# The first two products of a token half joined into one matmul of 512 columns, in the dense blocks of a two-layer transformer step

**Trace summary.** One profiled execution on the slowest core, in us unless ns is written; L12 is line 12 of the kernel. 1 busy time (PEld: TensorE's weight loads), 2 busy tenths in 40 slices (PEclk: granted clock), 3 DMA queues, 4 the chain that ended last, 5 costly groups with the idle time before them and its releaser, 6 DMA issues. The chain is left out here.

```text
span 1768.8 us, 37807 instructions
## 1 busy us (share of the span) xinstructions
PE 1634.7 (92%) x14970; PEld 1491.4 (84%) x14970; DVE 599.0 (34%) x1212; ACT 575.9 (33%) x1142; POOL 722.0 (41%) x503
## 2 busy tenths in 40 slices
PE   6998889698899888999999999998979999999997
PEld 6998677476666688999999998987659999999996
DVE  2111011555455648111111147136548411111114
ACT  3221001355454436422322224126434531222313
POOL 6641231344255457634344336412137644434420
PEclk9998899699999999999999999998989999999998
DMA  8336885264454543533333322324223333233201
GB/s 211 98 84 168 271 272 171 75 186 150 138 162 149 151 132 120 167 119 108 108 120 93 87 61 73 86 83 155 60 77 115 105 110 89 85 90 103 80 22 49
DMA packets 297288, 211.56 MB, mean 120 GB/s; under 512 B 34149, under 2 KB 290329, under 8 KB 296601
## 3 DMA queue, kind: packets, MB, share of 16 engines
q1 hardware_dynamic: 279000, 175.69, 33.4%
q0 software_dynamic: 7552, 20.06, 3.6%
q10 hardware_dynamic: 10560, 13.41, 2.8%
HBM read 199.02 MB, written 18.42 MB: 123 GB/s over the span
## 5 line engine op out<-in xcount | busy, mean ns | idle before, releaser
L1648 POOL TENSOR_TENSOR w_low_t<-w_raw,w_high_t 128x1024 fp32r<-128x1024 f32 (+1 forms) x130 | 306.5, 2366 | 334.2 <-ACT w_high_t L1753 334.2
L1733 PE MATMUL ps<-x_high,w_high_t 128*128 128x256 f32 (+1 forms) x1488 | 425.8, 286 | 18.0 <-POOL w_low_t L1648 15.7
L1735 PE MATMUL ps<-x_high,w_low_t 128*128 128x256 f32 (+1 forms) x1488 | 422.0, 284 | 0.0
L1734 PE MATMUL ps<-x_low,w_high_t 128*128 128x256 f32 (+1 forms) x1488 | 421.2, 283 | 0.0
L1733 PEld LDWEIGHTS ps<-x_high,w_high_t 128*128 128x128 f32 x1488 | 282.3, 190 | 20.8 <-POOL w_low_t L1648 16.4
L1734 PEld LDWEIGHTS ps<-x_low,w_high_t 128*128 128x128 f32 x1488 | 282.5, 190 | 0.2
L1735 PEld LDWEIGHTS ps<-x_high,w_low_t 128*128 128x128 f32 x1488 | 282.4, 190 | 0.0
L1753 ACT CAST w_high_t<-w_raw 128x1024 fp32r<-128x1024 f32 (+1 forms) x130 | 131.9, 1024 | 154.5 <-PE ps L1735 126.1
L1875 DVE TENSOR_TENSOR h_t<-silu_t,ps 128x256 f32<-128x256 f32 (+1 forms) x88 | 37.4, 425 | 364.9 <-PE ps L1735 358.3
L1733 PE MATMUL ps<-hid_high,w_high_t 128*128 128x264 f32 (+1 forms) x542 | 153.6, 283 | 0.0
L1735 PE MATMUL ps<-hid_high,w_low_t 128*128 128x264 f32 (+1 forms) x542 | 153.2, 283 | 0.0
(11 more groups left out here) (373 smaller groups left out, 3216.2 us busy)
## 6 DMA issues: line engine op xcount, KB each, us to landing
w_raw<-in_ffn_w_gu SPq DMA_DIRECT2D x88, 512.0 KB, 3.8
pages<-in_cache_slc SPq DMA_DIRECT2D x192, 128.0 KB
rows<-in_cache_cmp SPq DMA_DIRECT2D x123, 128.0 KB, 5.0
w_raw<-in_ffn_w_down SPq DMA_DIRECT2D x32, 448.0 KB, 3.4
w_raw<-in_gla_w_in SPq DMA_DIRECT2D x24, 512.0 KB, 3.7
rows<-in_cache_cmp ACTq DMA_DIRECT2D x70, 128.0 KB, 5.7
pages<-in_cache_slc POOLq DMA_DIRECT2D x64, 128.0 KB, 2.8
w_raw<-in_ffn_w_down SPq DMA_DIRECT2D x16, 512.0 KB, 3.7
```

The lines of the kernel that those rows point to most:

```text
L1648: nc.gpsimd.tensor_tensor(low(u)[:, 0:k], raw[:, u % RAW, 0:k], high(u)[:, 0:k].bitcast(F32), ALU.subtract).then_inc(low_done, 1)
L1733: nc.tensor.matmul(psum(i), high(u)[:, k, :], a[0][:, at, c], start=(k == 0), stop=False)
L1734: nc.tensor.matmul(psum(i), high(u)[:, k, :], a[1][:, at, c], start=False, stop=False)
L1735: ins = nc.tensor.matmul(psum(i), low(u)[:, k, :], a[0][:, at, c], start=False, stop=(k == t.kc - 1))
```

**Starting point.**

| | before |
|---|---|
| time, median of 3 runs | 1774.41 us (1772.95 to 1775.4) |
| span of the profiled execution | 1768.8 us |
| TensorE matmul busy | 1634.7 us, 92% |
| TensorE weight load busy | 1491.4 us, 84% |
| VectorE busy | 599.0 us, 34% |
| ScalarE busy | 575.9 us, 33% |
| GpSimd busy | 722.0 us, 41% |
| mean granted TensorE clock | 0.959 |

**Reference program.**

```python
yp = layer_norm(DN_ALPHA * yp + mp, ln_g[i, 0], ln_b[i, 0])
...
yp = layer_norm(DN_ALPHA * yp + swiglu(yp, ffn_w_gu[i], ffn_w_down[i]), ln_g[i, 1], ln_b[i, 1])
```

**Modification.** The two products with high weights of a first-half pass become one matmul: its moving operand is a view of both parts of the activations (2 x 256 columns), its result fills all 512 columns of the bank, and the product with low weights is added to the second 256 of them. What takes a first-half result must add the bank's two halves, which a VectorE `tensor_reduce` over a view of the bank does. For a gate pass ScalarE's SiLU then reads that sum from SBUF and no longer the bank; for an up pass and a residual pass VectorE makes the sum into a new buffer (`whole`) and goes on from there. Second-half passes stay as they were. The ring of split weights goes from 9 slots to 8. The two parts of the activations are allocated as one tensor. `LAST_ROWS`, `rows_of` and `G_SPLIT` are other names for the values used before.

```diff
+FOLD = 256
+SPLIT = ((0, FOLD), (FOLD, NTOK))
-RAW, RING, AHEAD, BEGUN = 4, 9, 2, 2
+RAW, RING, AHEAD, BEGUN = 4, 8, 2, 2
...
+def folded_product(nc, bank, high, low, parts, k, n, at=None):
+
+    at = k if at is None else at
+    nc.tensor.matmul(bank[:, 0:2 * FOLD].rearrange("p (a n) -> p a n", a=2), high, parts[2][:, :, at, 0:FOLD],
+                     start=(k == 0), stop=False)
+    return nc.tensor.matmul(bank[:, FOLD:2 * FOLD], low, parts[0][:, at, 0:FOLD], start=False, stop=(k == n - 1))
...
+        whole = sb("whole", [P, 2, FOLD])
...
+        def both_parts(i):
+
+            return ps[:, (i + begun) % STAT, 0:2 * FOLD].rearrange("p (a n) -> p n a", a=2)
...
+                    if hf == 0:
+                        ins = folded_product(nc, ps[:, (i + begun) % STAT], high(u)[:, k, :], low(u)[:, k, :], a, k, t.kc, at)
+                        continue
...
+                if passes[i][1] == 0:
+                    act.wait_ge(gate_sum, gates_folded(i))
+                    nc.scalar.activation(sg[:, g % 4, 0:w], sg[:, g % 4, 0:w], ACT.Silu).then_inc(silu_done, 1)
+                    return
...
-                if t.what == "up":
+                if t.what == "gate" and hf == 0:
+                    g = walk.gates[i]
+                    made(dve, i)
+                    if g >= 4:
+                        dve.wait_ge(hl_done, g - 3)
+                    nc.vector.tensor_reduce(sg[:, g % 4, 0:w], both_parts(i), AX.X, ALU.add).then_inc(gate_sum, 1)
+                elif t.what == "up":
                     j = walk.ups[i]
+                    up = psum(i)
+                    if hf == 0:
+                        made(dve, i)
+                        up = whole[:, 0]
+                        if walk.others[i]:
+                            dve.wait_ge(out_done, walk.others[i])
+                        after(nc.vector.tensor_reduce(up, both_parts(i), AX.X, ALU.add))
...
-                    nc.vector.tensor_copy(t.dst[:, t.m, c], psum(i)).then_inc(out_done, 1)
+                    if hf == 0:
+                        nc.vector.tensor_reduce(t.dst[:, t.m, c], both_parts(i), AX.X, ALU.add).then_inc(out_done, 1)
+                    else:
+                        nc.vector.tensor_copy(t.dst[:, t.m, c], psum(i)).then_inc(out_done, 1)
...
+                    add = psum(i)
+                    if hf == 0:
+                        add = whole[:, 1]
+                        if walk.others[i]:
+                            dve.wait_ge(out_done, walk.others[i])
+                        after(nc.vector.tensor_reduce(add, both_parts(i), AX.X, ALU.add))
...
+        x_parts = top.enter_context(nc.sbuf_tensor("x_parts", [P, 2, KT, NTOK], F32R))
+        X = [x_parts[:, part] for part in range(2)] + [x_parts]
```

More of the change, by code:

```diff
@@ L1444 @@
 Final = namedtuple("Final", "y gain shift sums mean var std")
-SPLIT = ((0, 256), (256, NTOK))
-RAW, RING, AHEAD, BEGUN = 4, 9, 2, 2
+FOLD = 256
+SPLIT = ((0, FOLD), (FOLD, NTOK))
+G_SPLIT = ((0, 256), (256, NTOK))
+LAST_ROWS = tuple((t * P, t * P + n) for t, n in enumerate(ROWS))
+RAW, RING, AHEAD, BEGUN = 4, 8, 2, 2
 STAT = 6
@@ L1542, in phase_trunk @@
         own_high, own_low = sb("w_high", [P, RING - AHEAD, KT, P], F32R), sb("w_low", [P, RING - AHEAD, KT, P], F32R)
[L1543 to L1546, removed]
+        sq = sb("ln_sq", [P, KT, NTOK - FOLD])
+        total = sb("ln_sum", [P, 2, NTOK - FOLD])
+        sd = sb("ln_sd", [P, NTOK - FOLD])
+        sg, h = sb("silu", [P, 4, NTOK - FOLD]), sb("h", [P, 4, NTOK - FOLD])
+        whole = sb("whole", [P, 2, FOLD])
         high_done, low_done, mm_done = sem("w_high"), sem("w_low"), sem("mm")
         silu_done, out_done, hh_done, hl_done = sem("silu"), sem("out"), sem("h_high"), sem("h_low")
-        dve_own = sem("dve_own")
+        dve_own, gate_sum = sem("dve_own"), sem("gate_sum")
         sum_done, mean_done, centred, squared, folded, var_done, std_done, scaled, normed, xh_done, xl_done = (
@@ L1591, in y_bank, with rows_of, gates_folded @@
             return (6, 6, 6, 0, 2)[t] + f
+        def rows_of(t):
+            return LAST_ROWS[t][1] - LAST_ROWS[t][0]
         def psum(i):
             return ps[:, (i + begun) % STAT, 0:width(passes[i][1])]
+        def both_parts(i):
+            return ps[:, (i + begun) % STAT, 0:2 * FOLD].rearrange("p (a n) -> p n a", a=2)
+        def gates_folded(i):
+            return sum(walk.kind[j] == "gate" and passes[j][1] == 0 for j in range(i + 1))
         def made(eng, i):
@@ L1695, in turn @@
                     for k in range(4):
-                        ins = nc.tensor.transpose(ps[0:ROWS[t], y_bank(t, f), k * P:(k + 1) * P],
-                                                  xT[:, 4 * f + k, t * P:t * P + ROWS[t]], cst["ident"][:])
+                        ins = nc.tensor.transpose(ps[0:rows_of(t), y_bank(t, f), k * P:(k + 1) * P],
+                                                  xT[:, 4 * f + k, slice(*LAST_ROWS[t])], cst["ident"][:])
                     ins.then_inc(tr_done, 1)
@@ L1773, in turned @@
             def turned(t):
-                r = slice(0, ROWS[t])
+                r = slice(0, rows_of(t))
                 if t == 2:
@@ L1874, in _ @@
                         dve.wait_ge(hl_done, j - 3)
-                    nc.vector.tensor_tensor(h[:, j % 4, 0:w], sg[:, j % 4, 0:w], psum(i), ALU.mult).then_inc(out_done, 1)
+                    nc.vector.tensor_tensor(h[:, j % 4, 0:w], sg[:, j % 4, 0:w], up, ALU.mult).then_inc(out_done, 1)
                     dve.wait_ge(hh_done, j + 1)
@@ L1884, in _ @@
                     x = xT[:, t.m, c]
+                    add = psum(i)
[4 more added lines that the diff above has]
+                        after(nc.vector.tensor_reduce(add, both_parts(i), AX.X, ALU.add))
                     if t.first:
-                        ins = nc.vector.scalar_tensor_tensor(out=x, in0=x, scalar=ALPHA, in1=psum(i), op0=ALU.mult,
+                        ins = nc.vector.scalar_tensor_tensor(out=x, in0=x, scalar=ALPHA, in1=add, op0=ALU.mult,
                                                              op1=ALU.add)
                     else:
-                        ins = nc.vector.tensor_tensor(x, x, psum(i), ALU.add)
+                        ins = nc.vector.tensor_tensor(x, x, add, ALU.add)
                     ins.then_inc(out_done, 1)
@@ L2088, in width @@
         def width(i):
-            lo, hi = SPLIT[PASSES[i][1]]
+            lo, hi = G_SPLIT[PASSES[i][1]]
             return hi - lo
@@ L2179, in project @@
                 split(pe, u)
-                c = slice(*SPLIT[hf])
+                c = slice(*G_SPLIT[hf])
                 out = ps[:, i % 2, 0:width(i)]
@@ L2313, in next_pass @@
                 pe.wait_ge(st_done, 8 * (len(KV) - 1) + 2 * (u + 1))
-                c = slice(*SPLIT[0])
-                out = ps[:, BEGUN + u, 0:c.stop]
                 for kk in range(KT):
-                    nc.tensor.matmul(out, cst["w_high"][:, u, kk, :], X[0][:, kk, c], start=(kk == 0), stop=False)
-                    nc.tensor.matmul(out, cst["w_high"][:, u, kk, :], X[1][:, kk, c], start=False, stop=False)
-                    ins = nc.tensor.matmul(out, cst["w_low"][:, u, kk, :], X[0][:, kk, c], start=False, stop=(kk == KT - 1))
+                    ins = folded_product(nc, ps[:, BEGUN + u], cst["w_high"][:, u, kk, :], cst["w_low"][:, u, kk, :], X, kk, KT)
                 ins.then_inc(cst["pre_mm"], 1)
@@ L2373, in _ @@
                         act.wait_ge(mm_done, n + 1)
-                        nc.scalar.copy(r[:, u, slice(*SPLIT[hf])], ps[:, n % 2, 0:width(n)]).then_inc(r_act, 1)
+                        nc.scalar.copy(r[:, u, slice(*G_SPLIT[hf])], ps[:, n % 2, 0:width(n)]).then_inc(r_act, 1)
                     if hf == 1 and u + AHEAD < NR:
@@ L2504, in _ @@
                     dve.wait_ge(mm_done, n + 1)
-                    nc.vector.tensor_copy(r[:, u, slice(*SPLIT[hf])], ps[:, n % 2, 0:width(n)]).then_inc(r_dve, 1)
+                    nc.vector.tensor_copy(r[:, u, slice(*G_SPLIT[hf])], ps[:, n % 2, 0:width(n)]).then_inc(r_dve, 1)
                 elif kind == "logsig":
@@ L2698, in build @@
         S["x_at"] = nc.sbuf_base
-        X = [top.enter_context(nc.sbuf_tensor("x_" + n, [P, KT, NTOK], F32R)) for n in ("high", "low")]
+        x_parts = top.enter_context(nc.sbuf_tensor("x_parts", [P, 2, KT, NTOK], F32R))
+        X = [x_parts[:, part] for part in range(2)] + [x_parts]
         Wo = io["nsa_w_out"][0].rearrange("(j a r d) n -> a d j r n", j=2, a=2, r=R)
@@ L2751, in build @@
         cst["w_low_rank"] = nc.alloc_sbuf_tensor_at("w_low_rank", [P, KT, 32], F32, offset=T["o_at"] - NTOK * 4)
-        H = [nc.alloc_sbuf_tensor_at("hid_" + n, [P, KT, NTOK], F32R, offset=wide_at + i * KT * NTOK * 4)
-             for i, n in enumerate(("high", "low"))]
+        h_parts = nc.alloc_sbuf_tensor_at("hid_parts", [P, 2, KT, NTOK], F32R, offset=wide_at)
+        H = [h_parts[:, part] for part in range(2)] + [h_parts]
```

**Forecast.** TensorE was taken to bound the dense blocks: near 1,300 matmuls fewer at 12 ns save 15.6 us, less about 7 us for VectorE's sums at the norms and the shorter ring, so 9 us gained: 1765 us, range 1757 to 1775.

**After the run.** About level: a run takes 0.23% less time than it did.

| | before | after |
|---|---|---|
| time, median of 9 runs each | 1774.41 us (1772.09 to 1776.86) | 1770.09 us (1766.21 to 1772.45) |
| ratio after to before, 95% interval | | 0.9977 [0.9968, 0.9985] |
| span of the profiled execution | 1768.8 us | 1764.5 us |
| matmuls in the trace | 14970 | 13658 |
| mean granted TensorE clock | 0.959 | 0.959 |

The change gains 4.3 us (2.7 to 5.7 us by the interval). The forecast was 1765 us, a gain of 9 us: the time lies within its range of 1757 to 1775 us, but the gain is 4.3 us where 9 were forecast.

What follows compares the result with a forecast made beforehand.

Steps and rivals of the forecast that it cites:

- the saving per joined matmul: First-half passes of the dense blocks: one matmul of every three goes, near 1,300 at 12 ns each, 15.6 us off TensorE.
- the price of a column: TensorE's dense matmuls: eight more columns cost 3 ns, 0.37 ns a column, so 256 columns take at most 107 ns.
- VectorE's sums and the shorter ring give back 7 us: Norms and weight ring: sums ahead of three norms give back 4 to 8 us, the ring 1 us; about 7 together.
- The 0.7 us for one sum: Behind every first-half pass: a VectorE sum of 128x512 from PSUM, estimated at 0.7 us beside a copy's 687 ns.
- two to four sums on VectorE's chain at each of three norms: Second-half norms under the next layer's first-half passes: sums of 1.4 to 2.8 us come ahead, 4 to 8 us in all.
- 1 us had been counted for the ring: Split-weight ring, one slot shorter: takes up to one pass of slack from the casts at the norms, 1 us.
- TensorE bounds the dense blocks: Dense blocks: TensorE sets the time, busy through whole passes.
- The other way that was feared: Norms and hidden units: sums at 1.4 us and the ring hold up TensorE, 20 us; kernel near 1780 us; slower 0.11.
- One statement was too strong: Dense blocks: nothing but the norms between layers makes TensorE wait.

**Why the prediction missed the size of the gain.**

**Main cause.** The kernel gained 4.3 us where 9 were forecast, because the saving per joined matmul was put at 12 ns and measures 5 to 6. A pass of eight steps went from 2.85 to 2.80 us; with the joined matmul alone parted again it is 2.85 us, and the kernel takes 1774.77 us, 1.0001 [0.9991, 1.0011] of the kernel before. So the join is the whole gain, and it is small because TensorE's time goes with columns, which the change leaves alone.

**The step that failed: the price of a column.** The prediction read starts 119 ns apart at 256 columns and 122 ns at 264, took 0.37 ns a column from the difference, so at most 107 ns for 256 columns, and put the other 12 ns of each matmul down to the instruction. A price per column was taken from a difference of eight columns and carried over 256. One nanosecond more in that difference moves the price by 0.125 ns a column, and the remainder at 256 columns by 32 ns: the reading could not tell 12 ns from nothing. In the trace after, the same two sizes stand 117.6 and 121.7 ns ahead of the next start, which would give 0.51 ns a column. Sizes far apart give a firmer price: 256 columns take 117.6 ns, 384 took 176.0 in a kernel whose joined matmul was cut to that width, and 512 take 232.4, so 0.448 ns a column over 256 columns, and about 3 ns remain for the instruction with its weight load (5 ns, if 256 columns are taken at the 118.6 ns that they need beside others of their size). What was used as an upper bound, 256 columns in 107 ns at 2.4 GHz (0.417 ns each), is a floor that these matmuls don't reach at a granted clock of 1.00: their excess over it is 11 ns at 256 columns, 16 at 384 and 19 at 512. It grows with the columns, so most of it can't be saved by fewer instructions. Three matmuls of 256 in a row take 355.8 ns, one of 512 and one of 256 take 350.0.

The Trainium skill, page "TensorE: Matmul & The Clock Gate", section "Back-to-back issue gap", puts the isolated gap of a matmul at the columns over 2.4 GHz and 2.5 ns more. The fixed part agrees with the 3 ns here. The column part doesn't: by it 512 columns are an estimate of 215.8 ns, and the trace has 232.4, which decides. By its fixed part alone the estimate for 1312 joins is 3.3 us.

**The other term: VectorE's sums and the shorter ring give back 7 us.** This was too large as well, and in the other direction, which hid part of the first miss: that the time still fell into the range is luck, two terms too large with opposite signs. The 0.7 us for one sum was right (690 ns). Its place was not: the prediction put two to four sums on VectorE's chain at each of three norms, 4 to 8 us in all. But at the last of them VectorE already idled three times, for 1.75, 0.46 and 0.70 us, and with two sums of 0.69 us added these gaps were 1.31, 0.23 and 0.47 us: most of the sums fell into them. From TensorE's product for the mean to that for the variance the three norms took 11.49, 10.99 and 11.50 us before and 11.81, 11.01 and 11.83 after, 0.7 us more in all. TensorE's waits for the variance rose from 12.3 to 13.3 us and those for the low parts of the activations fell from 2.3 to 1.6. With the matmuls parted and sums and ring left in, the kernel was 0.2 us above the kernel before, from 1.6 below to 2.0 above. The kernel before with only its ring of split weights cut to 8 slots took 1773.74 us, 0.9991 [0.9980, 1.0003], where 1 us had been counted for the ring.

**From 5 ns to 4.3 us.** 1312 steps at 5.0 ns would be 6.6 us. In the two traces 5.0 us of it appear, in the stretches where TensorE never waits. Between mean and variance of a norm a shorter pass is a longer wait: at the last norm that stretch is 11.83 us with the joined matmul and 11.82 with it parted. This covers 72 of the steps, worth 0.4 us. Another 2.2 us were lost around the norms and in the linear attention, 1.4 of them where the clock fell to 0.62 for 4.5 us behind a wait of 2.0 us, and 1.5 us came from ahead of the changed code. The low clock is not bound to the join or the sums: the same 32 steps took 13.0 us in the trace after and 11.4 in that of a kernel with the same sizes of matmul and the same sums (one matmul reads two distant pieces), and the parted kernel's trace has a low clock elsewhere, a mean of 0.97 in 660 to 710 us. Neither the 2.2 us nor the 1.5 us is shown to belong to the change.

**What was right.** TensorE bounds the dense blocks, the gain comes from its passes, and the kernel got faster. The other way that was feared, 20 us lost through a sum at half the copy's pace, didn't come: the sum takes 690 ns and the copy 687. One statement was too strong, though it moves nothing here: not only the norms make TensorE wait. It waits 15.7 us for split weights, in two waits of which the longer is 10.1 us, in both kernels.

**What stays open.** Why a column of these float32 products costs 0.44 to 0.46 ns at a granted clock of 1.00 and not 0.417. Reading two distant pieces was excluded (117.5 ns against 117.6); nothing else was tried. Nor was it tried whether the 5 to 6 ns of a join go with the matmul or with the weight load that it also saves.

**What to carry to other kernels.**

To learn what an instruction costs apart from its columns, compare sizes that differ by a factor, not by a few per cent, or the remainder is the reading error times the size; where the trace has only close sizes, give the fixed cost a range from zero up. Joining matmuls of 256 columns that share weights saved 5 to 6 ns each here, with the weight loads hidden under the columns. Work added to an engine on a chain costs little where it falls into that engine's own idle gaps (two sums of 0.69 us lengthened a norm by 0.33 us at most), so read what ends the idle time ahead of each step before adding the new work to the chain.

**What the runs showed of the hardware.**

- A matmul with weights of its own has a floor near 112 ns, an estimate from two runs. Cut to 128 columns it is followed by the next start after 60 ns, but that next matmul then takes about 55 ns longer (230 in place of 173 with 384 columns). A pair of 512 and 128 columns took 344 ns where 512 and 256 take 350. The floor lies just under what 256 columns take (117.6 ns); if it is the load of the weights, the loads are barely hidden at 256 columns. The Trainium skill, page "TensorE: Matmul & The Clock Gate", section "LDWEIGHTS (loading the stationary operand)", gives a load as its columns over 1.2 GHz, an estimate of 107 ns for 128; the 112 and 113 ns that the runs leave for a short matmul lie 5% above it.
- Two distant pieces of 128 columns are read at the pace of one of 256: 117.5 ns against 117.6.
- A VectorE sum of two halves of a PSUM bank, 512 columns read with a stride of 256 elements in the innermost place, took 690 ns, as long as the copy of 512 columns (687 ns).
